# Splitting the low parts of a two-part weight between VectorE and GpSimd in the gate and up projection of a two-block transformer

## Chip, cores and metric

One Trainium2 chip, one core. The metric is the time of one execution in microseconds on the device; the kernel before takes 2512.01 us (median of three runs). Engines are written as the profile writes them: PE (TensorE), PEld (its weight loads), DVE (VectorE), ACT (ScalarE), POOL (GpSimd), SP (SyncE, which issues the transfers).

## The reference, cut to what matters

A first block of two layers (attention and a mixture of product-key experts) is followed by a second block (convolution and sparse attention, cross attention, feed forward), on 256 rows of width 1024. The change is in the feed forward of the second block alone, near the end of the program:

```python
hn = rmsnorm(h, norm_ffn_pre)
g, up = jnp.split(hn @ w_gate_up, 2, axis=-1)      # 1024 -> 2 x 2816
h = h + rmsnorm((jax.nn.silu(g) * up) @ w_down, norm_ffn_post)
```

All values are float32.

## The kernel before, in words

**Products in two parts.** A float32 factor is held as a high part (the value rounded to the type fp32r) and a low part (the value minus its high part). A product is the sum of three matmuls: high by high, high by low, low by high. For the weights, ACT makes the high part `wh` (a copy, line 1414) and POOL or DVE makes the low part `wl = ring - wh` (a subtraction; line 510 on POOL, line 2102 on DVE).

**Chunks and quarters.** The gate and up weights come in 22 chunks (`NFB`) of 1 MB: 128 columns of the gate and 128 of the up projection, for all 1024 inputs. A chunk lands in one of two slots of `ring` (slot 0 for even chunks, slot 1 for odd ones) and is worked on in four quarters q = 0 to 3, each of 128 x 512 numbers. `wh` and `wl` hold one chunk only, quarter by quarter. I write q0 to q3, and "the low of q2" for the subtraction that makes the low part of the third quarter.

**Who does what for a chunk.** All five engines run their own program, and semaphores order them:

- SP waits until a slot is free (`chunk_free[s]` is 2) and issues the transfer (line 319).
- ACT makes the four high parts, each as soon as PE has left that quarter of the chunk before (`parts_free[q]`). Its order within a chunk is: high q0, q1, q2, then silu of the chunk before (line 1836), then high q3.
- POOL makes the lows of q0, q1, q2 (function `low`, called by `chunk`, `low_parts` and `low_rest`); after q2 it adds 1 to `chunk_free[s]`.
- DVE makes the low of q3 (its own function `low`, line 2098), and adds 1 to `chunk_free[s]` too.
- PE (`chunk_by_cols`, lines 860 to 880) waits at the start of each quarter for `parts_ready[q]`, then runs 12 matmuls; 48 for a chunk.

**What DVE does for a chunk's result.** `gate_up(s, at)` (line 2913) takes the result out of PSUM: it waits for PE's last matmul of the chunk, multiplies the gate half by the rows' scales (line 2915) and the up half too (2916), waits for ACT's silu (2919), and multiplies the two (2920). DVE's order is written out by hand: the low of q3 of chunk c+1 stands between `gate_up` of chunk c and `gate_up` of chunk c+1. Chunks 2 to 19 run in a loop of two chunks a pass (`dve.Fori`, line 2932), so that DVE's branch lies ahead of the low of each even chunk.

**Chunk 0** is made earlier, while the rows' norm is computed; it is not touched. **The down projection** follows: `stage_down` (line 2924) splits its inputs on DVE (a cast, 2926, and a subtraction, 2927), POOL makes the lows of q0 to q2 of its chunks and DVE that of q3; PE's matmuls there are line 895.

The two places of DVE's program that the change touches:

```python
            gate_up(0, 0)
            low(1, 3)
            gate_up(1, 1)
            with dve.Fori(1, NFB // 2 - 1) as i:
                for s in (0, 1):
                    low(s, 3)
                    gate_up(s, 2 * i + s)
            low(0, 3)
            gate_up(0, NFB - 2)
            low(1, 3)
            dve.wait_ge(x_used, 1)
```

Of the kernel before, what the change touches and what calls it, by code (L numbers as in the profile page):

```python
# [31 lines left out]
NFB = FF // P  # L32
# [10 lines left out]
def build(nc, A, out):  # L43
# [4 lines left out]
    with ctx:  # L48
# [3 lines left out]
        def sem(name):  # L52
            return ctx.enter_context(nc.semaphore(name))
# [94 lines left out]
        chunk_free = [sem(f"chunk_free{s}") for s in (0, 1)]  # L148
# [70 lines left out]
        dve_lows_done = sem("dve_lows_done")  # L219
# [252 lines left out]
        def _(pool):  # L472
            def own(ins):
                ins.then_inc(pool_own, 1)
                pool.wait_ge(pool_own, 1)
                pool.sem_inc(pool_own, -1)
# [15 lines left out]
            def power(n, at=0):  # L492

                pool.wait_ge(var_ready, 1)
                pool.sem_inc(var_ready, -1)  # L495
                pool.tensor_tensor(rstd[:, at:at + n], ve[:, at:at + n], mhalf[:, :].to_broadcast([P, n]),  # L496
                                   ALU.pow).then_inc(rstd_ready, 1)
# [8 lines left out]
            def low(s, q, parts=3):  # L506

                pool.wait_ge(high_ready[q], 1)
                pool.sem_inc(high_ready[q], -1)  # L509
                part = pool.tensor_tensor(wl[:, q, :], ring[:, s, q * QW:(q + 1) * QW],  # L510
                                          wh[:, q, :].bitcast(F32), SUB)
                if q < parts - 1:
                    part.then_inc(parts_ready[q], 1)
                else:
                    own(part)
                    pool.sem_inc(parts_ready[q], 1)
                    pool.sem_inc(chunk_free[s], parts - 2)

            def chunk(s, parts=3):
                for q in range(parts):  # L520
                    low(s, q, parts)

            def low_parts(n, parts=3):

                with pool.Fori(0, n // 2):
                    for s in (0, 1):
                        chunk(s, parts)

            def low_rest(n, parts=3):

                chunk(1, parts)
                with pool.Fori(0, n // 2 - 1):
                    for s in (0, 1):
                        chunk(s, parts)

            for l in range(DEPTH):
                if l:
                    low(0, 2)
                    low_rest(N_IN - 2)
                else:  # L540
                    low_parts(N_IN - 2)
# [77 lines left out]
                kv_lows(1, 2)  # L619
                power(4, 20)  # L620
                low(0, 0)
                power(4, 28)
                low(0, 1)
# [47 lines left out]
            low(0, 1)  # L671
            low(0, 2)
            power(TT)
            low_rest(NFB)
            low_parts(NFB // 2 - 1)
            chunk(0)
            power(1)
# [1171 lines left out]
        def _(dve):  # L1849
            def own(ins):  # L1850

                ins.then_inc(dve_own, 1)
                dve.wait_ge(dve_own, 1)
                dve.sem_inc(dve_own, -1)
# [237 lines left out]
            def take_rows(s):  # L2092

                dve.wait_ge(dve_full[s], 1)
                dve.sem_inc(dve_full[s], -1)
                dve.sem_inc(parts_free[3], 1)

            def low(s, q, freed=1):

                dve.wait_ge(high_ready[q], 1)  # L2100
                dve.sem_inc(high_ready[q], -1)  # L2101
                part = dve.tensor_tensor(wl[:, q, :], ring[:, s, q * QW:(q + 1) * QW],  # L2102
                                         wh[:, q, :].bitcast(F32), SUB)
                if q < 3:
                    part.then_inc(parts_ready[q], 1)
                else:
                    own(part)
                    dve.sem_inc(parts_ready[3], 1)
                    dve.sem_inc(chunk_free[s], freed)
# [90 lines left out]
            for l in range(DEPTH):  # L2200
# [134 lines left out]
                for i in range(3):  # L2335
                    s = i % 2
# [339 lines left out]
            for c, work in enumerate((lambda: lag(1), lambda: lag(2), gated_conv, lambda: rotate(0, 0, 8))):  # L2676
                s = c % 2
# [235 lines left out]
            def gate_up(s, at):  # L2913
                take_rows(s)
                dve.tensor_tensor(gsc[:, s, :], PS[:, 2 * s, 0:S], rowsc, MUL).then_inc(gate_scaled, 1)
                own(dve.tensor_tensor(ffT[:, at, :], PS[:, 2 * s + 1, 0:S], rowsc, MUL))
                dve.sem_inc(slot_free[s], 1)
                dve.wait_ge(silu_done, 1)
                dve.sem_inc(silu_done, -1)
                own(dve.tensor_tensor(ffT[:, at, :], ffT[:, at, :], sil[:, s, :], MUL))  # L2920
                dve.sem_inc(act_used, 1)

            def stage_down(c, j):
# [2 lines left out]
                own(dve.tensor_copy(xh[:, k, :], f))  # L2926
                dve.tensor_tensor(xl[:, k, :], f, xh[:, k, :].bitcast(F32), SUB).then_inc(wst_ready[j], 1)

            gate_up(0, 0)
            low(1, 3)  # L2930
            gate_up(1, 1)
            with dve.Fori(1, NFB // 2 - 1) as i:
                for s in (0, 1):
                    low(s, 3)
                    gate_up(s, 2 * i + s)
            low(0, 3)
            gate_up(0, NFB - 2)
            low(1, 3)
            dve.wait_ge(x_used, 1)
            dve.sem_inc(x_used, -1)  # L2940
            for j in range(2):
# [114 lines left out]
```

## Time and profile before

| | us |
|---|---|
| median of three runs | 2512.01 |
| lowest, highest | 2510.6, 2514.97 |
| span of the profiled execution (first to last instruction) | 2506.7 |
| of it, gate and up projection, chunks 1 to 21 (2309.7 to 2433.5) | 123.8 |
| PE busy, DVE busy, ACT busy, POOL busy over the span | 2415.1, 1745.4, 1343.7, 710.7 |

The span runs from the first to the last instruction of one profiled execution; the profiled execution has no time of its own listed beside its span, so the span is set against the median: 5.3 us of the median lie outside it. A busy PE in the profile is not PE at its peak: matmuls overlap, and a matmul shown as 0.28 us starts 0.12 us after the one before it.

### The profile page before, as it was taken

What the parts mean: (1) busy time and instruction counts of PE and PEld (TensorE: products, weight loads), DVE (VectorE), ACT (ScalarE), POOL (GpSimd) and SP (SyncE); (2) the same over time, 40 slices, a digit from 0 to 9 for tenths busy, and PEclk for the clock granted to TensorE, in tenths of its full rate; (3) what the DMA queues carried; (4) which work ended last, traced back from release to release, by engine and by line L of the source; (5) the groups of instructions that cost most, each with busy time, mean ns of one, the idle gap of its engine ahead of it and who ended that gap; (6) DMA issues with size and microseconds to landing.
All of it is one profiled execution on the core that took longest, in us unless ns stands there. A gap on an engine that the chain in (4) does not pass through costs nothing. (4 is left out here: it accounts for less than half of the span.)

```text
span 2506.7 us, 57329 instructions
## 1 busy us (share of the span) xinstructions
PE 2415.1 (96%) x16509; PEld 2210.5 (88%) x16509; DVE 1745.4 (70%) x3945; ACT 1343.7 (54%) x2396; POOL 710.7 (28%) x564
## 2 busy tenths in 40 slices
PE   7999999999999999999999999999999999899998
PEld 6889999999888888888999999988888887688996
DVE  5647777887777777564777788777777767556346
ACT  3545555676555555454455567665555543434443
POOL 5665444000000000566544400000000043134665
PEclk9999999999999999999999999999999999999999
DMA  6244566444566666623466644556666644432454
GB/s 242 89 145 167 211 230 225 164 155 171 186 236 245 238 243 237 244 85 138 166 217 223 229 164 152 182 175 247 234 247 236 243 161 155 144 135 105 176 189 151
DMA packets 98053, 475.31 MB, mean 190 GB/s; under 512 B 11808, under 2 KB 13344, under 8 KB 50720
## 3 DMA queue, kind: packets, MB, share of 16 engines
q1 hardware_dynamic: 97392, 472.91, 52.9%
q8 instruction: 46, 0.75, 0.1%
q10 hardware_dynamic: 560, 1.19, 0.1%
q14 instruction: 55, 0.45, 0.1%
HBM read 438.41 MB, written 35.65 MB: 189 GB/s over the span
## 5 line engine op out<-in xcount | busy, mean ns | idle before, releaser
L1414 ACT ACTIVATE wh<-ring 128x512 fp32r<-128x512 f32 x1428 | 882.1, 627 | 621.4 <-ACTq L1413 617.9
L2102 DVE TENSOR_TENSOR wl<-ring,wh 128x512 fp32r<-128x512 f32 x961 | 672.7, 705 | 275.0 <-DVEq L2101 257.2
L1099 PE MATMUL PS<-xh,wh 128*128 128x256 f32 x2048 | 593.9, 290 | 6.9 <-PEq L1095 5.4
L1099 PE MATMUL PS<-xl,wh 128*128 128x256 f32 x2048 | 579.9, 283 | 0.0
L1099 PE MATMUL PS<-xh,wl 128*128 128x256 f32 x2048 | 579.9, 283 | 0.0
L510 POOL TENSOR_TENSOR wl<-ring,wh 128x512 fp32r<-128x512 f32 x295 | 391.2, 1349 | 292.9 <-POOLq L509 289.4
L895 PE MATMUL PS<-wh,xh 128*128 128x512 f32 x1088 | 425.3, 391 | 2.2 <-PEq L892 2.2
L895 PE MATMUL PS<-wh,xl 128*128 128x512 f32 x1088 | 423.5, 389 | 0.0
L895 PE MATMUL PS<-wl,xh 128*128 128x512 f32 x1088 | 423.4, 389 | 0.0
L1099 PEld LDWEIGHTS PS<-xh,wh 128*128 128x128 f32 x2048 | 392.7, 192 | 12.8 <-issue 12.1
L1099 PEld LDWEIGHTS PS<-xl,wh 128*128 128x128 f32 x2048 | 393.3, 192 | 0.0
L1099 PEld LDWEIGHTS PS<-xh,wl 128*128 128x128 f32 x2048 | 392.8, 192 | 0.0
L496 POOL TENSOR_TENSOR rstd<-ve,mhalf 128x1 f32<-128x1 f32 (+3 forms) x30 | 31.2, 1039 | 1238.9 <-POOLq L495 1214.8
L636 POOL TENSOR_TENSOR wl<-ring,wh 128x512 fp32r<-128x512 f32 x144 | 206.3, 1434 | 226.7 <-POOLq L635 226.1
L895 PEld LDWEIGHTS PS<-wh,xh 128*128 128x128 f32 x1088 | 204.2, 188 | 49.2 <-issue 7.3
L895 PEld LDWEIGHTS PS<-wh,xl 128*128 128x128 f32 x1088 | 204.2, 188 | 42.9
L895 PEld LDWEIGHTS PS<-wl,xh 128*128 128x128 f32 x1088 | 204.3, 188 | 41.9 <-issue 0.5
L870 PE MATMUL PS<-xh,wh 128*128 128x256 f32 x688 | 196.7, 286 | 6.8 <-PEq L866 6.6
L870 PE MATMUL PS<-xl,wh 128*128 128x256 f32 x688 | 194.6, 283 | 0.0
L870 PE MATMUL PS<-xh,wl 128*128 128x256 f32 x688 | 194.5, 283 | 0.0
L1635 ACT ACTIVATE stg<-PS 128x256 f32<-128x256 f32 x256 | 97.8, 382 | 155.2 <-ACTq L1630 92.6
L1701 ACT ACTIVATE xh<-gains 128x256 fp32r<-128x256 f32 x248 | 103.5, 417 | 130.4 <-ACTq L1699 129.2
(339 smaller groups left out, 3817.4 us busy)
## 6 DMA issues: line engine op xcount, KB each, us to landing
ring<-in_peer_u SPq DMA_DIRECT2D x128, 1024.0 KB, 4.8
ring<-in_peer_v SPq DMA_DIRECT2D x128, 1024.0 KB, 4.8
acts<-stg SPq DMA_DIRECT2D x124, 256.0 KB, 2.1
gains<-acts SPq DMA_DIRECT2D x124, 256.0 KB, 4.9
ring<-in_w_in SPq DMA_DIRECT2D x24, 1024.0 KB, 4.9
ring<-in_w_gate_up SPq DMA_DIRECT2D x22, 1024.0 KB, 4.8
ring<-in_peer_wq SPq DMA_DIRECT2D x16, 1024.0 KB, 4.8
ring<-in_w_down SPq DMA_DIRECT2D x11, 1024.0 KB, 4.8
```

The source lines that it names most:

```text
L496: pool.tensor_tensor(rstd[:, at:at + n], ve[:, at:at + n], mhalf[:, :].to_broadcast([P, n]), ALU.pow).then_inc(rstd_ready, 1)
L510: part = pool.tensor_tensor(wl[:, q, :], ring[:, s, q * QW:(q + 1) * QW], wh[:, q, :].bitcast(F32), SUB)
L636: pool.tensor_tensor(wl[:, q, :], ring[:, s, q * QW:(q + 1) * QW], wh[:, q, :].bitcast(F32), SUB).then_inc(parts_ready[q] if q == 0 else p ...
L870: last = pe.matmul(PS[:, 2 * s + b, 0:S], w[:, q, k * CW + b * P:k * CW + (b + 1) * P], x[:, 2 * q + k, :], start=q + k + i == 0, stop=q + ...
L895: last = pe.matmul(acc[:, t, c * 512:(c + 1) * 512], (xh, xl)[x][:, at + j, t * P:(t + 1) * P], w[:, q, :], start=begin and j + i == 0, st ...
L1099: last = pe.matmul(PS[:, 2 * j, 0:S], w[:, q, k * P:(k + 1) * P], x[:, at, :], start=at + i == 0, stop=at + i == 9)
L1414: act.activation(wh[:, q, :], ring[:, s, q * QW:(q + 1) * QW], ACT.Copy).then_inc(high_ready[q], 1)
L1635: last = act.activation(stg[:, s, j * S:(j + 1) * S], PS[:, 2 * j, 0:S], ACT.Gelu)
L1701: act.activation(wst[0][:, j, :], buf[:, j * S:(j + 1) * S], ACT.Copy).then_inc(cast_ready[j], 1)
L2102: part = dve.tensor_tensor(wl[:, q, :], ring[:, s, q * QW:(q + 1) * QW], wh[:, q, :].bitcast(F32), SUB)
```

## The change

In the gate and up projection, for chunks 1 to 21, the low of q2 moves from POOL to DVE, which now makes q2 and then q3 ahead of `gate_up` of that chunk. POOL makes q0 and q1 only, and adds its 1 to `chunk_free` after q1. POOL then waits for a new signal of DVE (`dve_lows_done`), given after DVE's low of q3 of chunk 21, before it begins with the down projection's lows.

```diff
                 else:
                     own(part)
                     pool.sem_inc(parts_ready[q], 1)
-                    pool.sem_inc(chunk_free[s], parts - 2)
+                    pool.sem_inc(chunk_free[s], max(parts - 2, 1))
...
             power(TT)
-            low_rest(NFB)
+            low_rest(NFB, 2)
+            pool.wait_ge(dve_lows_done, 1)
+            pool.sem_inc(dve_lows_done, -1)
             low_parts(NFB // 2 - 1)
...
+            def two_lows(s):
+                low(s, 2)
+                low(s, 3)
+
             gate_up(0, 0)
-            low(1, 3)
+            two_lows(1)
             gate_up(1, 1)
             with dve.Fori(1, NFB // 2 - 1) as i:
                 for s in (0, 1):
-                    low(s, 3)
+                    two_lows(s)
                     gate_up(s, 2 * i + s)
-            low(0, 3)
+            two_lows(0)
             gate_up(0, NFB - 2)
-            low(1, 3)
+            two_lows(1)
+            dve.sem_inc(dve_lows_done, 1)
             dve.wait_ge(x_used, 1)
```

## Rows read from the trace of the kernel before

**Rows 1.** The page: span, and busy time of each engine.

```profile
span 2506.7 us, 57329 instructions
PE 2415.1 (96%) x16509; PEld 2210.5 (88%) x16509; DVE 1745.4 (70%) x3945; ACT 1343.7 (54%) x2396; POOL 710.7 (28%) x564
```

**Rows 2.** Busy time by stretch: chunks 1 to 21 (columns named in the first line).

```profile
core 0: us, PE busy (x) PEld busy (x) DVE busy (x) ACT busy (x) POOL busy (x), PEclk, DMA share, GB/s
2309.70:2433.50 123.80, 122.69 (x1011) 121.36 (x1009) 49.61 (x89) 57.47 (x106) 79.28 (x63) 1.00 0.50 176
```

**Rows 3.** Timeline of PE (start, us, operation, idle before and its releaser).

```profile
2315.20 0.36 PE L870 MATMUL PS<-xh,wh 128*128 128x256 f32 x1 [0.95 <-PEq L866]
...
2409.76 0.28 PE L870 MATMUL PS<-xh,wl 128*128 128x256 f32 x1
2410.05 0.36 PE L870 MATMUL PS<-xh,wh 128*128 128x256 f32 x1
2410.24 0.28 PE L870 MATMUL PS<-xl,wh 128*128 128x256 f32 x1
2410.36 0.28 PE L870 MATMUL PS<-xh,wl 128*128 128x256 f32 x1
...
2433.54 0.47 PE L895 MATMUL PS<-wh,xh 128*128 128x512 f32 x1
```

**Rows 4.** Timeline of POOL; the last row from a narrower window, one low alone.

```profile
2396.86 3.80 POOL L510 TENSOR_TENSOR wl<-ring,wh 128x512 fp32r<-128x512 f32 x3 [2.56 <-POOLq L509]
2401.91 4.06 POOL L510 TENSOR_TENSOR wl<-ring,wh 128x512 fp32r<-128x512 f32 x3 [1.25 <-POOLq L509]
2408.60 1.30 POOL L510 TENSOR_TENSOR wl<-ring,wh 128x512 fp32r<-128x512 f32 x1 [2.63 <-POOLq L509]
```

**Rows 5.** Timeline of DVE: ahead of chunk 2, then chunks 16 to 18.

```profile
2319.32 0.69 DVE L2102 TENSOR_TENSOR wl<-ring,wh 128x512 fp32r<-128x512 f32 x1 [0.50 <-DVEq L2101]
...
2398.61 0.42 DVE L2915 TENSOR_TENSOR arena<-PS,arena 128x256 f32<-128x256 f32 x1 [2.99 <-DVEq L2095]
...
2399.81 1.13 DVE L2920 TENSOR_TENSOR arena<-arena 128x256 f32 x1 [0.44 <-DVEq L2919]
2401.63 0.69 DVE L2102 TENSOR_TENSOR wl<-ring,wh 128x512 fp32r<-128x512 f32 x1 [0.69 <-DVEq L2101]
...
2406.60 0.69 DVE L2102 TENSOR_TENSOR wl<-ring,wh 128x512 fp32r<-128x512 f32 x1 [0.35 <-DVEq L2101]
2410.28 0.42 DVE L2915 TENSOR_TENSOR arena<-PS,arena 128x256 f32<-128x256 f32 x1 [2.98 <-DVEq L2095]
```

**Rows 6.** Timeline of ACT: silu of chunk 15, high parts of chunk 18.

```profile
2399.25 0.42 ACT L1836 ACTIVATE arena<-arena 128x256 f32<-128x256 f32 x1 [1.52 <-ACTq L1835]
...
2407.79 1.67 ACT L1414 ACTIVATE wh<-ring 128x512 fp32r<-128x512 f32 x3 [1.70 <-ACTq L1413]
```

**Rows 7.** Line 2920 in chunks 1 to 21 (ns min/median/max).

```profile
L2920 DVE TENSOR_TENSOR arena<-arena x21: 424/734/1285, 2313.4 to 2429.2; 128x256 f32 x18, 128x256 f32<-128x256 f32 x3
```

**Rows 8.** Timeline of DVE in the first block: two lows back to back.

```profile
474.29 1.28 DVE L2102 TENSOR_TENSOR wl<-ring,wh 128x512 fp32r<-128x512 f32 x2
```

**Rows 9.** Timelines of ACT and DVE around chunk 1.

```profile
2311.58 1.28 ACT L1836 ACT_TABLE_LOAD   x1 [3.98 <-ACTq L1835]
...
2314.21 0.69 DVE L2102 TENSOR_TENSOR wl<-ring,wh 128x512 fp32r<-128x512 f32 x1 [0.35 <-DVEq L2101]
```

**Rows 10.** Timelines of POOL, DVE and PE at the start of the down projection.

```profile
2431.94 4.14 POOL L510 TENSOR_TENSOR wl<-ring,wh 128x512 fp32r<-128x512 f32 x3 [2.54 <-POOLq L509]
...
2432.39 1.29 DVE L2927 TENSOR_TENSOR xl<-arena,xh 128x256 fp32r<-128x256 f32 x1
...
2439.59 0.47 PE L895 MATMUL PS<-wh,xh 128*128 128x512 f32 x1 [0.20 <-PEq L892]
...
2442.51 0.47 PE L895 MATMUL PS<-wh,xh 128*128 128x512 f32 x1 [1.31 <-PEq L892]
```

## The prediction

> **What bounds the kernel now.** First the page: PE is busy for 96% of the span, POOL for 28%, DVE for 70% [rows 1]. The change touches only chunks 1 to 21 of the gate and up projection, so next come the busy times of that stretch: PE 122.69 of 123.80 us, DVE 49.61, ACT 57.47, POOL 79.28, the granted clock at 1.00, the 2.4 GHz level [rows 2]. So there is little to win here. PE's timeline says how little. Its products start 0.12 us apart [rows 3], so a chunk of 48 takes 5.76 us. Chunk 1 was held before its last quarter: that begins at 2315.20, and chunk 2 follows 12 products (1.44) later, or 1.51 with the 0.07 that a held start costs (below), at 2316.71. The down projection begins at 2433.54 [rows 3]. Twenty chunks in 116.83 us are 115.2 of products and **1.6 us of waiting**. That is all that the change can take away in steady work.
>
> Where do those 1.6 us come from? Follow slot 0 through chunks 16 and 18. DVE's low of q3 of chunk 16 ends at 2401.63 + 0.69 = 2402.32 [rows 5] and frees the slot; the next high part starts 5.47 us later at 2407.79 [rows 6], POOL's low of q0 0.81 after that and lasts 1.30 [rows 4], and PE starts at 2410.05, 0.15 after its end [rows 3]. The product after a held one comes 0.19 later and not 0.12: 0.07 more. So **a hold costs PE 0.15 + 0.07 = 0.22 us past the end of what it waits for.**
>
> **Costs, part by part.** All times of a chunk are counted from S, where its first product would start if not held: 0.12 after the last product of the chunk before. That last product is at 2409.76 and DVE's take at 2410.28 [rows 3, 5]: the take is at S + 0.40.
>
> *Removed from POOL:* 21 lows of 1.30 us [rows 4]. In the kernel before POOL's three lows (2396.86 to 2400.66) reach over DVE's last product of `gate_up`, which started at 2399.81 and lasted 1.13, to 0.28 after POOL's end [rows 4, 5]; alone it takes 0.42, and its median is 0.73 [rows 7]. With q2 gone POOL ends 1.25 earlier, ahead of that product, so I take 0.42 for it.
>
> *Added to DVE:* 21 lows of 0.69 us [rows 5]. Two in a row take 1.28 together [rows 8], so the second starts 0.60 after the first. The point is where it stands. The low of q2 of chunk c is behind `gate_up` of chunk c-1, which cannot begin before PE has ended chunk c-1. PE wants it 24 products into chunk c, at S + 2.88. DVE's chain: take at 0.40; last product of `gate_up` 1.20 after that (2398.61 to 2399.81, its wait for silu included [rows 5, 6]), 0.42 long; a gap of 0.35 to an odd chunk's low and 0.69 to an even one's, where the loop's branch lies [rows 5]; 0.69 for the low. It ends at S + 3.06 (odd) or S + 3.40 (even). With the 0.22 of a hold, PE goes on as if at 3.28 or 3.62: **held by 0.40 or 0.74 us in every chunk**. Before, POOL's low of q2 came in time (chunk 16: 2400.66, with S near 2398.2, so 2.5 us in, 0.4 ahead). DVE's start is tied to PE's end, so the hold comes back in each chunk and no slack builds up.
>
> The sum: odd chunks 3 to 21, 10 x 0.40 = 4.0; even chunks 4 to 18, 8 x 0.74 = 5.9; chunks 2 and 20, at the loop's entry and exit (gap 0.50 [rows 5]), 2 x 0.55 = 1.1. Chunk 1: its `gate_up` waits for a table load on ACT, 1.28 us [rows 9], so the low at 2314.21 to 2314.90, which was q3's, is now q2's. PE starts q2 at 2315.05 with 24 products left, where it had 12 left at 2315.20: +1.3. If POOL's low for chunk 2 gets in between DVE's two lows there, 0.3 more. Together **12.3 us**.
>
> *Given back:* the 1.6 us of waiting for slots. The low of q3 now ends at S + 0.40 + 1.62 + 0.69 + 0.60 + 0.69 = S + 4.00 in an even chunk; in chunk 16 it was at about S + 4.1 (2402.32). So the slot is freed no later, and the next start, 11.7 us on (5.47 + 0.81 + 1.45 + 4.0), is 0.9 us inside two chunks of 6.16 and 6.50. q3 itself is ready 0.7 us ahead of PE. Net so far +10.7.
>
> *POOL's wait for the new signal.* Queued behind it are all the down projection's lows, and PE waits for those. DVE gives it at about S + 3.95 of chunk 21; POOL's first low for the down projection was at 2431.94 [rows 10], S + 4.3 with S near 2427.6, held by its transfer. So it costs nothing, with 0.3 us of cover. Of queues, SP's transfers follow the slots as costed, and POOL's own queue holds nothing else there until the final norm.
>
> *Start of the down projection.* DVE gets to staging its inputs 0.60 us later than before against S, PE only 0.40; and more of the four staging operations now fall beside POOL's lows, where one was stretched to 1.29 from 0.42 [rows 10]. PE waits for DVE's chain there already, 0.20 and 1.31 us [rows 10]. Bounds: both waits go (-1.5), or three more operations are stretched by 0.87 (+2.6). I take +1.0, above the middle, since DVE is the late one there now.
>
> Total +11.7 on the median of 2512.0 (the span of 2506.7 moves alike): 2523.7, forecast **2523.5 us**.
>
> **A rule weighed.** POOL's low takes 1.30 us and DVE's 0.69 [rows 4, 5], 1.9 times as long. The Trainium skill, Trainium Architecture — The Big Picture, in its table of engines, advises against streaming elementwise work on GpSimd, twice as slow as VectorE; the rows agree. By it alone 21 x 0.61 = 12.8 us would be saved. But the row of chunk 16 shows POOL's slower low of q2 done 0.4 us before PE wants it: its length is not on the path, and DVE's shorter one buys nothing when it starts 2.4 us into the chunk. The saving as a whole is rival C.
>
> **Rivals.**
>
> *A, DVE keeps up (not slower).* If the low of q2 ends by S + 2.66, PE never waits, the 1.6 us of slot waits go too, and the time is 2510.4. For it: DVE is idle for 74 us of the stretch [rows 2] and its last product is freed of POOL. Against it: that relief is already in my chain, and the idle time lies before the take, where DVE waits in order behind `gate_up`. It would need 0.40 us out of a chain of which every link is a row.
>
> *B, a convoy on the shared port (slower still).* A DVE operation that starts while POOL runs waits for POOL's instruction [rows 4, 5]. If POOL's lows of q0 and q1 slide to S + 2.4, each low of q2 waits half of 1.30 on average: 21 x 0.65 = 13.6 more, 2537. The Trainium skill, SBUF — State Buffer, section Who interferes with whom, says that an operation of VectorE with two inputs in SBUF and a GpSimd one that reads SBUF take the shared port in turn, the first for its whole instruction; the row of 2399.81 agrees. Against it: POOL starts at S + 3.9 and ends two lows at about S + 0.3 of the next chunk, clear of DVE's 1.6 to 3.4.
>
> *C, the whole saving of the lows counts (faster).* 2499; it needs POOL on the path, which the 2.5 us idle ahead of its lows [rows 4] speaks against.
>
> **How the numbers follow.** Forecast 0.87, A 0.07, B 0.04, C 0.02. Faster or slower by over 0.2%, 5.0 us, is about what a measurement of this kernel can tell from no change. The forecast's own ends: 10.7 - 1.5 is 9.2, with the even gap hidden in half of the even chunks 7.7, and 1 for the median's own scatter: 2518.5. Upwards 10.7 + 2.6 + 0.3 and 2 for the scatter: 2528. A, B and C lie outside, 0.13 together. Faster 0.02, same 0.07, slower 0.91.
>
> **What would show it.** PE held at the start of q2 in each of chunks 1 to 21, by about 0.4 and 0.7 us in turn, with DVE's low ending 0.15 before; chunk periods near 6.16 and 6.50; line 2920 at 0.42 throughout; no holds at chunk starts; POOL's lows two at a time. I am wrong if chunks keep to 5.76, if line 2920 stays stretched, or if PE waits at q0 or q3 instead.

## The result, and the profile after

The kernel after takes **2523.99 us** (median of five runs, 2521.68 to 2525.43), the kernel before 2510.6 us in the five runs beside them: a ratio of 1.0048, 95% interval 1.0038 to 1.0059. It is slower by about 0.5%, 13.4 us between the medians. The forecast was 2523.5 us. The profiled execution took 2523.99 us with a span of 2522.1, 15.4 longer than the span before [rows 1]. In the runs on record the time is mostly 1.8 to 1.9 us above the span, so the profiled execution of before took about 2508.5; most of the 5.3 us that the part ahead sets outside its span is scatter between runs.

The page of the kernel after, the rows that answer to [rows 1]:

```profile
span 2522.1 us, 57331 instructions
PE 2421.8 (96%) x16509; PEld 2215.0 (88%) x16509; DVE 1753.6 (70%) x3966; ACT 1344.0 (53%) x2396; POOL 682.4 (27%) x543
```

POOL has 21 instructions fewer and DVE 21 more: the change does what it says. The busy shares hardly move, and say nothing of the loss.

Busy time by stretch, after (columns as in [rows 2]): chunks 1 to 21, then three stretches in and behind them:

```profile
2310.55:2446.85 136.30, 127.52 (x1011) 123.53 (x1010) 55.38 (x109) 58.37 (x106) 54.24 (x42) 0.99 0.46 160
2316.00:2320.00 4.00, 4.00 (x22) 3.75 (x23) 1.45 (x1) 0.63 (x1) 2.58 (x2) 0.65 0.26 43
2453.50:2457.50 4.00, 3.93 (x10) 3.12 (x11) 2.76 (x7) 1.79 (x3) 1.59 (x2) 0.57 0.69 229
2330.00:2440.00 110.00, 104.11 (x835) 101.17 (x836) 42.54 (x86) 47.67 (x88) 45.53 (x36) 1.00 0.49 168
```

Chunks 1 to 21 took 136.30 us where they took 123.80 [rows 2]: 12.5 of the 15.4 are here. The granted clock is 1.00 from 2330 to 2440, so nothing of the steady loss is the clock's; in two short stretches its mean is 0.65 and 0.57, because a part of each (2317.20 to 2320.50 in the first) is granted 0.50, the 1.2 GHz level.

The timeline of DVE after, around chunks 16 to 18 (lines are two or more lower down: the take is 2917, `gate_up`'s last product 2922, a low 2104; "x2" are the two lows back to back):

```profile
2411.67 1.29 DVE L2104 TENSOR_TENSOR wl<-ring,wh 128x512 fp32r<-128x512 f32 x2 [0.69 <-DVEq L2103]
2415.87 0.43 DVE L2917 TENSOR_TENSOR arena<-PS,arena 128x256 f32<-128x256 f32 x1 [2.90 <-DVEq L2097]
...
2417.06 0.42 DVE L2922 TENSOR_TENSOR arena<-arena 128x256 f32 x1 [0.44 <-DVEq L2921]
2417.84 1.29 DVE L2104 TENSOR_TENSOR wl<-ring,wh 128x512 fp32r<-128x512 f32 x2 [0.35 <-DVEq L2103]
...
2423.23 0.42 DVE L2922 TENSOR_TENSOR arena<-arena 128x256 f32 x1 [0.44 <-DVEq L2921]
2424.34 1.29 DVE L2104 TENSOR_TENSOR wl<-ring,wh 128x512 fp32r<-128x512 f32 x2 [0.68 <-DVEq L2103]
```

And PE's first product behind each of the first two pairs of lows:

```profile
2412.51 0.36 PE L872 MATMUL PS<-xh,wh 128*128 128x256 f32 x1 [0.51 <-PEq L868]
...
2418.68 0.36 PE L872 MATMUL PS<-xh,wh 128*128 128x256 f32 x1 [0.18 <-PEq L868]
```

This is the predicted picture. The first of the two lows at 2411.67 is that of q2; with 0.69 us [rows 5] it ends at 2412.36, and PE goes on 0.15 later. For the odd chunk, 2417.84 + 0.69 = 2418.53, and 2418.68. PE's holds stand at q2 of every chunk. From 2412.51 to 2418.68 is 6.17 us, and the next product held at q2, that of an even chunk, came 6.50 later; a chunk without holds takes 5.76. `gate_up`'s last product, whose median was 0.73 [rows 7], is at 0.42 to 0.43 in all 21 chunks:

```profile
L2922 DVE TENSOR_TENSOR arena<-arena x21: 424/425/427, 2314.3 to 2442.2; 128x256 f32 x18, 128x256 f32<-128x256 f32 x3
```

### The profile page after: what moved, and what is told of

Read it like the earlier page. It is cut to its first block and busy times, and to the rows that moved or that the text cites. A ratio compares the mean times of both kernels' runs of the same rounds, so it can differ in the third digit from the quotient of the medians.

```text
span 2522.1 us, 57331 instructions
## 1 busy us (share of the span) xinstructions
PE 2421.8 (96%) x16509; PEld 2215.0 (88%) x16509; DVE 1753.6 (70%) x3966; ACT 1344.0 (53%) x2396; POOL 682.4 (27%) x543
## 5 line engine op out<-in xcount | busy, mean ns | idle before, releaser
L2104 DVE TENSOR_TENSOR wl<-ring,wh 128x512 fp32r<-128x512 f32 x982 | 689.3, 709 | 273.8 <-DVEq L2103 254.5
L510 POOL TENSOR_TENSOR wl<-ring,wh 128x512 fp32r<-128x512 f32 x274 | 364.6, 1351 | 335.3 <-POOLq L509 331.6
L636 POOL TENSOR_TENSOR wl<-ring,wh 128x512 fp32r<-128x512 f32 x144 | 205.6, 1429 | 228.4 <-POOLq L635 227.8
```

## The experiments

Eight kernels were run, four beside each other on a chip and then four more. A common yardstick first. The stretches ahead of chunk 1, which no version touches, are not the same in every execution: chunk 1's first product starts at 2309.70 before, 2310.55 after, and between 2307.55 and 2313.73 in the experiments' profiles. That scatter hides terms of one or two microseconds in the times. So the table also gives, from each profile, the length of chunks 1 to 21, what lies behind them, and PE's holds in those chunks, summed by the quarter ahead of which they stand (each hold is the distance of two products' starts less 0.12). The lengths come from one profiled execution each.

| kernel | time, ratio to before (95%) | chunks 1 to 21 | behind them | holds at q0, q1, q2, q3 |
|---|---|---|---|---|
| before | 1 | 123.84 | 73.19 | 1.06, 0, 0, 1.11 |
| after | 2523.99, 1.0048 (1.0038 to 1.0059) | 136.31 | 75.24 | 0.09, 0, 12.12, 0.29 |
| e1, q2 ahead | 2515.23, 1.0019 (1.0011 to 1.0028) | 127.54 | 74.62 | 0.68, 1.59, 0, 2.73 |
| e2, unrolled | 2521.09, 1.0047 (1.0034 to 1.006) | 133.01 | 74.29 | 1.07, 0, 9.08, 0.33 |
| e3, chunk 1 | 2520.54, 1.0036 (1.0023 to 1.0049) | 133.39 | 75.34 | 0, 0, 9.77, 1.11 |
| e4, chunk 21 | 2524.26, 1.0052 (1.0039 to 1.0065) | 135.02 | 74.29 | 0.83, 0, 11.43, 0.32 |
| e5, signal alone | 2509.48, 0.9994 (0.9985 to 1.0003) | 123.97 | 74.11 | 1.00, 0, 0, 1.11 |
| e6, all on VectorE | 2509.16, 0.9995 (0.9986 to 1.0004) | 123.34 | 73.18 | 0, 0, 0, 1.11 |
| e7, signal late | 2525.0, 1.005 (1.0036 to 1.0064) | 136.97 | 71.99 | 0, 0, 12.13, 0.09 |
| e8, e6 and e7 | 2508.0, 0.9984 (0.9975 to 0.9993) | 123.07 | 72.49 | 0, 0, 0, 1.11 |

The 1.11 at q3 is chunk 1, where `gate_up` of chunk 0 waits for the table load [rows 9].

### e1: the same work, the low of q2 one place earlier

```diff
+            low(1, 2)
             gate_up(0, 0)
-            two_lows(1)
+            low(1, 3)
+            low(0, 2)
             gate_up(1, 1)
             with dve.Fori(1, NFB // 2 - 1) as i:
                 for s in (0, 1):
-                    two_lows(s)
+                    low(s, 3)
+                    low(1 - s, 2)
                     gate_up(s, 2 * i + s)
```

(and likewise behind the loop)

> VectorE still makes the low parts of q2 and q3, but that of q2 of chunk c now stands ahead of gate_up of chunk c-1 in its order, in time that it idles. Theory (PE is held because the low of q2 stands behind gate_up): the holds of 0.4 and 0.75 us at q2 go, chunks come back to 5.76 to 5.85 us, and the time to 2508 to 2513 us; the slot waits of before may go too, as the low of q3 ends some 0.7 us earlier. Rival 1 (VectorE's second low as such costs, by its length or by the port that it shares with GpSimd): the time stays at 2520 us or more. Rival 2 (GpSimd's wait for the new signal and the start of the down projection make the loss): the time falls by nothing, 2522 to 2525 us.

The 12.12 us of holds at q2 are gone to the last hundredth, with the same lows on the same engines. **That settles the cause of these holds: the place in VectorE's order, not the second low.** Rival 2 falls, and rival 1 falls as the cause of the holds at q2. But the time, 2515.2, missed the expected range by 2 us. There are new holds, at q1 of chunks 3, 8, 12, 15 and 18 (about 0.3 each) and at q3 (1.01 in chunk 16, and 0.5 more than before in chunk 1), and what lies behind chunk 21 is 1.4 us longer than before. Two timelines of e1 around chunk 16, VectorE's and GpSimd's:

```profile
2402.70 1.39 DVE L2104 TENSOR_TENSOR wl<-ring,wh 128x512 fp32r<-128x512 f32 x1 [2.87 <-DVEq L2103]
...
2406.30 1.80 DVE L2104 TENSOR_TENSOR wl<-ring,wh 128x512 fp32r<-128x512 f32 x1 [0.68 <-DVEq L2103]
```

```profile
2401.00 2.55 POOL L510 TENSOR_TENSOR wl<-ring,wh 128x512 fp32r<-128x512 f32 x2 [2.58 <-POOLq L509]
2406.27 2.97 POOL L510 TENSOR_TENSOR wl<-ring,wh 128x512 fp32r<-128x512 f32 x2 [2.73 <-POOLq L509]
```

VectorE's low now falls beside GpSimd's two. The one at 2402.70 ends 0.54 us after GpSimd's pair (2403.55), the one at 2406.30, which is a low of q3, waits out GpSimd's first and takes 1.80 us where it takes 0.69 alone; GpSimd's pair is stretched from 2.55 to 2.97. Each of the five holds at q1 follows a GpSimd low of q1 that took 1.74 or 1.75 us and not 1.29. So the port in rival 1 has its price here, though not at q2. This is the mechanism of rival B, in a place where the forecast did not look for it. Why q3 of chunk 1 is later is not shown.

### e2: no branch in VectorE's loop

```diff
-            with dve.Fori(1, NFB // 2 - 1) as i:
+            for i in range(1, NFB // 2 - 1):
```

> As after, with VectorE's loop over chunks 2 to 19 written out, so that no branch stands ahead of the low of an even chunk. Theory: the gap ahead of an even chunk's low falls from 0.69 to 0.35 us, every hold at q2 is 0.41 us, the period of even chunks falls from 6.50 to 6.16, and the time by 8 x 0.34 + 2 x 0.15 = 3.0 us, to 2521. Rival (the holds come from the transfers or the slots, not from VectorE's chain): periods and time do not move, 2524 us.

The timeline of VectorE in e2, the pair of an even and of an odd chunk:

```profile
2416.06 1.29 DVE L2104 TENSOR_TENSOR wl<-ring,wh 128x512 fp32r<-128x512 f32 x2 [0.35 <-DVEq L2103]
...
2422.22 1.29 DVE L2104 TENSOR_TENSOR wl<-ring,wh 128x512 fp32r<-128x512 f32 x2 [0.35 <-DVEq L2103]
```

The gap is 0.35 ahead of both, the pairs stand 6.16 apart, and the sum at q2 is 3.04 us smaller, as expected (3.0). So the hold moves with VectorE's chain by what the one changed link is worth. Chunks 1 to 21 are 3.30 shorter. The time, 2521.1, is as forecast, but its ratio (1.0047) hardly differs from that of after: 3 us are within these intervals.

### e3: chunk 1's q2 left with GpSimd

```diff
-            low_rest(NFB, 2)
+            chunk(1)
+            low_parts(NFB - 2, 2)
...
             gate_up(0, 0)
-            two_lows(1)
+            low(1, 3)
```

> As after, but the low of q2 of chunk 1 stays with GpSimd, made long before VectorE's gate_up of chunk 0 waits for the table load. Theory: PE is held before q3 of chunk 1 by 1.1 us as in the kernel before, not before q2 by 2.4; the second low that GpSimd got ahead of is gone; the time falls by the 2.9 us that chunk 1 cost, of which 1.3 to 1.6 are holds and the rest the stretch in which the granted clock is 0.5 behind the long hold; that stretch, at 2316 to 2320, goes too. So 2521 us. Rival (the clock's low stretch there is not tied to the hold): the clock still falls in the stretch and the time falls by 1.6 us at most, 2522.5.

Chunks 1 to 21 are 2.92 us shorter than after, chunk 1 itself 7.01 (after 9.89, before 7.01); the time is 3.4 lower, as expected. In after, the two lows of chunk 1, and GpSimd's two lows of the same moment, lasted, in the two engines' timelines,

```profile
2315.06 2.38 DVE L2104 TENSOR_TENSOR wl<-ring,wh 128x512 fp32r<-128x512 f32 x2 [0.35 <-DVEq L2103]
```

```profile
2315.36 3.22 POOL L510 TENSOR_TENSOR wl<-ring,wh 128x512 fp32r<-128x512 f32 x2 [5.64 <-POOLq L509]
```

2.38 us for VectorE's pair and not 1.29: a low of GpSimd's for chunk 2 got in between. In e3 the stretch from 2316 to 2320 has its full clock:

```profile
2316.00:2320.00 4.00, 3.05 (x26) 2.88 (x25) 1.12 (x2) 2.58 (x6) 2.27 (x2) 1.00 0.08 14
```

But that does not show that a hold of this length brings the clock down: in e2 and e4 PE is held by the same 2.4 us at the same place (distance of starts 2.51), and from 2316 to 2322 the clock is granted at 1.00 in both. Chunk 1 then takes 8.68 and 8.69 us. So of the 2.88 that chunk 1 lost in after, 1.67 are holds and 1.21 the clock; and in e2 and e4, where the clock stayed, PE is held ahead of chunk 3 instead (1.07 and 0.85 us; in after not at all), so that chunks 1 to 3 together differ from after by 0.7 only.

### e4 and e7: the start of the down projection

e4 leaves chunk 21's low of q2 with GpSimd (behind a signal that VectorE gives after the lows of chunk 20); e7 keeps the change, with the new signal later:

```diff
             two_lows(1)
-            dve.sem_inc(dve_lows_done, 1)
             dve.wait_ge(x_used, 1)
             dve.sem_inc(x_used, -1)
             for j in range(2):
                 stage_down(0, j)
+            dve.sem_inc(dve_lows_done, 1)
```

> As after, but the low of q2 of chunk 21 stays with GpSimd, and the signal to GpSimd is given after the lows of chunk 20. VectorE comes to the staging of the down projection 0.60 us earlier against PE. Theory: the hold of 2.5 us in the second chunk of the down projection and the low stretch of the clock behind it (0.57 granted from 2453.5 to 2457.5) go back to what the kernel before has, 0.4 and 1.5 us at full clock; with the 0.41 us hold of chunk 21 the time falls by 1.5 to 2.5 us, to 2521.5 to 2522.5. Rival (the staging is late for another reason): only the 0.41 us go, 2523.6.

> As after, but VectorE gives GpSimd the signal only after it has staged the first two inputs of the down projection, so that GpSimd's first lows cannot share the port with the staging. Theory (the tail's 2.1 us are staging operations held by GpSimd's lows, 1.3 to 1.4 us each where they take 0.3 to 0.4 alone, which makes VectorE late for the second chunk): the four staging operations take 0.3 to 0.43 us each, gate_up of chunk 21 starts within 0.5 us of PE's end, the hold of 2.64 us goes to 1.5 or less without a low stretch of the clock; GpSimd's first low starts 1.2 us later and holds PE by 0.7 to 1.1 at the start of the down projection. Tail 74.0 to 75.0 (75.24 in after, 73.19 in before); time 2522.5 to 2524. Rival (the tail is late for VectorE's second low alone): staging short, tail unchanged or longer by the new hold, 2524.5 to 2525.

The timeline of VectorE after, from the staging (lines 2928, 2929) to the low of q3 of the down projection's first chunk:

```profile
2444.82 0.29 DVE L2928 CAST xh<-arena 128x256 fp32r<-128x256 f32 x1 [0.54 <-DVEq L2947]
2445.26 1.29 DVE L2929 TENSOR_TENSOR xl<-arena,xh 128x256 fp32r<-128x256 f32 x1
2446.48 1.38 DVE L2928 CAST xh<-arena 128x256 fp32r<-128x256 f32 x1
2448.00 1.28 DVE L2929 TENSOR_TENSOR xl<-arena,xh 128x256 fp32r<-128x256 f32 x1
2449.21 0.41 DVE L2917 TENSOR_TENSOR arena<-PS,arena 128x256 f32<-128x256 f32 x1
...
2451.53 1.74 DVE L2104 TENSOR_TENSOR wl<-ring,wh 128x512 fp32r<-128x512 f32 x1 [0.72 <-DVEq L2103]
```

Three of the four staging operations are held by GpSimd's three lows of the same moment (one was before, [rows 10]); in GpSimd's timeline of after:

```profile
2444.95 4.05 POOL L510 TENSOR_TENSOR wl<-ring,wh 128x512 fp32r<-128x512 f32 x3 [3.91 <-POOLq L509]
2451.47 1.26 POOL L510 TENSOR_TENSOR wl<-ring,wh 128x512 fp32r<-128x512 f32 x1 [2.46 <-POOLq L509]
```

So `gate_up` of chunk 21 starts at 2449.21, 2.0 us after PE's result could have been taken (2446.85 + 0.40). VectorE's low of q3 stands behind it, meets GpSimd's next low (1.74 us and not 0.69), and ends at 2453.27. PE has come to the last quarter of the first chunk by then, and waits for this low (its line 894 belongs to the wait for `parts_ready`), with the low clock behind the hold:

```profile
2453.57 0.63 PE L897 MATMUL PS<-wh,xh 128*128 128x512 f32 x1 [2.36 <-PEq L894]
```

By the distance of the starts the hold is 2.53 us, and the next eight products start 0.43 apart and not 0.23, 1.6 us more. The expectations of e4 and e7 put this hold in the second chunk; it is the fourth quarter of the first. The waits of before, which are in the second chunk [rows 10], are gone in after.

Counted from the first product of chunk 21, e4 brings VectorE to the staging 0.7 us earlier, and GpSimd, which need not wait for the signal there (its low starts at 2445.25, 0.81 behind the high part), 0.6 earlier. The staging is held all the same (VectorE's timeline of e4, where these lines are 2932 and 2933):

```profile
2445.51 1.32 DVE L2933 TENSOR_TENSOR xl<-arena,xh 128x256 fp32r<-128x256 f32 x1
2446.75 1.38 DVE L2932 CAST xh<-arena 128x256 fp32r<-128x256 f32 x1
2448.27 1.28 DVE L2933 TENSOR_TENSOR xl<-arena,xh 128x256 fp32r<-128x256 f32 x1
```

PE's hold stays, at 2.42 us, and the time, 2524.3, is nearer to the rival's than to the theory's. The theory of e4, that VectorE's second low is what makes this hold, was wrong. In e7 GpSimd starts behind the staging, and VectorE's timeline reads

```profile
2445.53 0.43 DVE L2929 TENSOR_TENSOR xl<-arena,xh 128x256 fp32r<-128x256 f32 x1
2445.87 0.29 DVE L2928 CAST xh<-arena 128x256 fp32r<-128x256 f32 x1
2446.30 0.43 DVE L2929 TENSOR_TENSOR xl<-arena,xh 128x256 fp32r<-128x256 f32 x1
2447.53 0.42 DVE L2917 TENSOR_TENSOR arena<-PS,arena 128x256 f32<-128x256 f32 x1 [0.81 <-DVEq L2097]
```

VectorE is ahead of PE again (it waits 0.81 for the take), PE's hold at q3 is gone, its new hold at the start of the down projection, for GpSimd's first low, is 0.88, and what lies behind chunk 21 shrinks from 75.24 to 71.99 (expected 74.0 to 75.0). The two stretches together are 2.6 us shorter than after (208.96 and 211.55). The mechanism is shown by the rows. The times don't show it: the median, 2525.0, is not below after, and lies where the expectation put its rival.

### e5: the new signal alone

```diff
             low_rest(NFB)
+            pool.wait_ge(dve_lows_done, 1)
+            pool.sem_inc(dve_lows_done, -1)
...
             low(1, 3)
+            dve.sem_inc(dve_lows_done, 1)
             dve.wait_ge(x_used, 1)
```

> The kernel before with one part of the change alone: GpSimd waits, ahead of the down projection's lows, for a signal that VectorE gives after its low of q3 of chunk 21. Theory: the wait ends with or before GpSimd's own wait for the high part; the time is that of before, 2509 to 2512 us, and nothing of the tail's 2.1 us comes from it. Rival (the signal delays the down projection): 2512 to 2514 us.

No loss that the times can tell, as expected. The profile has 0.9 us more behind chunk 21, though: here, too, three staging operations were held by GpSimd's lows. GpSimd did not wait for the signal; its first low starts 0.81 us after the high part's start (2431.04 and 2430.23), as in chunk 18 before [rows 4, 6]. So this collision hangs on a few tenths of a microsecond, and falls out one way or the other without the change as well.

### e6 and e8: all lows of chunks 2 to 21 on VectorE

```diff
-            low_rest(NFB, 2)
+            chunk(1)
+            pool.sem_inc(pool_lows_done, 1)
...
             gate_up(0, 0)
-            two_lows(1)
+            low(1, 3)
+            dve.wait_ge(pool_lows_done, 1)
+            dve.sem_inc(pool_lows_done, -1)
+            three_lows(0)
             gate_up(1, 1)
             with dve.Fori(1, NFB // 2 - 1) as i:
                 for s in (0, 1):
-                    two_lows(s)
+                    low(s, 3, 2)
+                    three_lows(1 - s)
                     gate_up(s, 2 * i + s)
```

(and likewise behind the loop; `three_lows(s)` is `low(s, q)` for q = 0, 1, 2, and the third argument of `low` is what it adds to `chunk_free`; e8 also gives `dve_lows_done` after the staging, as e7)

> For chunks 2 to 21 VectorE makes all four low parts: q0, q1 and q2 of a chunk ahead of gate_up of the chunk before, q3 behind it; GpSimd idles in this stage (chunk 1 stays as in the kernel before). VectorE's work in the stage is larger than in any other version, some 4.5 of 5.76 us a chunk. Theory (what matters is where a low stands in VectorE's order, and what is left in e1_q2_ahead, 1.6 us of holds at q1 and 2.7 at q3, is the port shared with GpSimd): no holds at q1, q2, q3 after chunk 1, line of the last product at 0.42 and lows at 0.69 us throughout, periods of 5.76 to 5.80, stage of chunks 1 to 21 at 122.3 to 123.0 us (before 123.84, e1 127.54), the time 2509 to 2512 with the tail 1 to 2 us longer than before. Rival (VectorE's load as such makes the loss): periods above 6.0, 2515 us or more.

> e6_all_on_vector with the late signal of e7_signal_late. Theory: the stage as in e6, and the tail 0.5 to 1 us shorter than e6's where GpSimd's lows no longer hold the staging, 2508.5 to 2511 us; the hold of PE for GpSimd's first low (0.7 to 1.1) may eat this up. Rival: the late first low costs more than the staging gains, and it is slower than e6.

Busy time by stretch in e6, chunks 1 to 21, and VectorE's groups from chunk 2 on:

```profile
2307.55:2430.90 123.35, 121.42 (x1012) 121.08 (x1010) 81.83 (x148) 58.03 (x106) 3.57 (x4) 1.00 0.51 181
```

```profile
L2105 DVE TENSOR_TENSOR wl<-ring,wh 128x512 fp32r<-128x512 f32 x78 | 52.0, 690 | 26.5 <-DVEq L2104 26.3
L2923 DVE TENSOR_TENSOR arena<-arena 128x256 f32 (+1 forms) x19 | 8.1, 425 | 8.4 <-DVEq L2922 8.4
```

VectorE is busy for 81.8 us, against 55.4 after and 49.6 before [rows 2], and **every one of chunks 2 to 20 takes 5.76 us**, with no hold inside. The load as such costs nothing here; the lows, at 0.69 in the mean, meet no GpSimd. The stage is 0.3 us longer than expected because the down projection's first product is held by 1.0 for the staging, which GpSimd's lows catch here too; what lies behind, expected 1 to 2 us longer than before, is not longer (73.18). e8 moves GpSimd's lows away, and is the one version whose interval lies below the kernel before: ratio 0.9984 (0.9975 to 0.9993), the time 0.5 below the expected range. By the profiles its two stretches take 195.6 us, before 197.0, so the part of the gain that can be traced is 1.5 us; what the times show beyond it is not explained here.

## Why the prediction was right

**The hold at q2** was the forecast's main term, and it came as worked out: 0.41 and 0.74 us a chunk (6.17 and 6.50 less 5.76) where it said 0.40 and 0.74. Chunks 2 to 21 together lost 9.6 us (126.42 against 116.83); the forecast had 12.3 - 1.3 - 1.6 = 9.4. e1 shows that the place in the order is the cause, e6 shows it again with still more lows on VectorE, and e2 shows that the branch's link of the chain was priced right; the other links are rows.

**Given back.** The slot waits went (q0: 1.06 to 0.09), q3 was ready in time from chunk 2 on (by the prediction's own figures with 1.44 - 0.60 = 0.84 us to spare, not 0.7), and the last product fell to 0.42, all as said. Rival C, the whole saving, fell. GpSimd's busy time in the stretch fell by 25 us and nothing was gained by it.

**Chunk 1** was under-sized: 1.3, or 1.6 with GpSimd between the lows, against 2.88. The holds were 1.67, as e2 and e4 show at full clock; the rest, 1.2, goes with the granted clock, which was at 0.50 for a while behind a hold of 2.4 us. Of the clock the forecast did not speak.

**The start of the down projection** was under-sized too: +1.0 against +2.05. The mechanism (staging operations beside GpSimd's lows) was named and is what the rows show, three held where one was. But the two bounds were not alternatives. Both former waits of PE went (0.37 and 1.47 by the distance of the starts), and the staging's delay came in at another place, as the 2.53 us ahead of the first chunk's last quarter; the 1.6 us of low clock behind it were in no term. The reason given was half wrong: the forecast put the hold on VectorE's being late. e4 took VectorE's second low away and the hold stayed; e7 took GpSimd's lows away and it went. The signal did delay GpSimd in after: its low began 1.44 us after the high part's start (2443.51 to 2444.95), not 0.81; PE, which wanted the low at 2446.85, did not wait for it.

**Luck in the number.** By the profiles the loss is 15.4 us: 0.85 ahead of the change, where the versions do not differ, then 2.88 + 9.6 + 2.05. That is 3.7 more than the forecast's 11.7, made up of the two small terms, that scatter, and 0.2 in the steady chunks. The medians rose by 13.4 only, and from 2510.6, 1.4 below the 2512.0 from which the forecast started. So the mechanism and the size of the main term were right, and that the time came out within 0.5 us of the forecast is in part luck.

**Rivals.** A (VectorE keeps up) fell: each link of the chain was a row, and none gave way. It is what e6 and e8 make true by another order. B (the convoy) did not happen in the steady chunks, where VectorE's lows keep their 0.69 us, but it did in chunk 1, at the start of the down projection, and in e1.

## What to carry to other kernels

When work moves from an engine with its own free timing to one with an order written by hand, price first the place where it will stand: what is ahead of it in that order, when that ends against the moment at which the bounding engine wants the result, and whether the start is tied to that engine's own end, in which case the delay comes back in every pass. Busy shares answer another question; in e6 the engine with the most added work held nothing up. And where VectorE and GpSimd both subtract from SBUF, let their operations not meet: in these rows a meeting cost VectorE's operation up to 1.1 us, on a low of 0.69 that met a GpSimd low of 1.29.

## What was not expected of the hardware

A hold of 2.4 us was followed by a lower granted clock in some executions and not in others, at the same place in the program: in chunk 1 by a mean of 0.65 in after and 0.57 in e7 (2316 to 2320 in both), in e2 and e4 by 1.00 as ever, and the hold was 2.39 to 2.40 us in all four. Of the holds at the down projection's first q3, those in after, e1 and e3 (2.48 to 2.53 us) were followed by 0.57 to 0.58 over some 4 us, that in e4 (2.42) was not. What decides was not tried. And a CAST with one input in SBUF (0.29 us alone) was held beside GpSimd's low to 1.38, just as the subtractions with two inputs were.
